# A hybrid block on one core: the first tile's products in fp32, TensorE active ahead of them, and transposes inside the preceding products

### What does this kernel compute?

```python
u    = rms_norm(h, attn_norm_g)                    # h: 1024 tokens x 1024, float32
proj = u @ w_in                                    # one projection, columns split:
sq, sk, sv, gq, gk, gv, gr, glr = split_cols(proj, IN_SIZES)
sb   = rms_norm(stick_breaking_attention(rms_norm(sq), rms_norm(sk), sv))   # 8 heads x 64
go   = rms_norm(gla_chunked(gq, gk, gv, log_g(glr))) * silu(gr)             # 4 heads
h    = h + concat(sb, go) @ w_out
v    = rms_norm(h, ffn_norm_g)
h    = h + hierarchical_moe(v, ...)                # 4 groups, then top 2 of 8 experts
```

### Which lines change?

Tile 0 gets a path of its own in unit 0: u is scaled in two halves, each half is turned and copied unsplit to `u_first` (in a part of `k_t` that is not yet in use), and eight fp32 products with the raw weights `win_raw` replace the 24 fp32r products. Tile 0's split into `u_h` and `u_l`, which later column groups need, is made from `u_first` in the loop step of tile 3. Twenty transposes of the identity stand at the head of TensorE's program. From tile 1 on, tile t + 1 is turned inside unit t, behind its fourth k step. ScalarE and VectorE run their steps in another order; x of tile 1 is loaded behind the first weight piece, the small q and k gains behind all of x, and tile 2's gain is applied on VectorE and not on GpSimd. SyncE waits for unit 0 before it loads piece 4, and GpSimd signals once more after the identity. In the diff, hunks that only declare names are left out.

```diff
--- before.py
+++ after.py
@@ -154,8 +155,12 @@
         k_dec = at("k_dec", R1 + 112 * KB, [P, TILES, 256])
         gq_t = at("gq_t", R1 + 120 * KB, [P, 2, T])
 
+        def by_pair(u):
+            return u[:, :, 0:P].rearrange("p (a b) n -> p a b n", b=2)
+
         x_in = [at(f"x_in{i}", R1 + (80 + 4 * i) * KB, [P, D]) for i in range(TILES)]
         u_row = [at(f"u_row{i}", R1 + (112 + 4 * i) * KB, [P, D]) for i in range(2)]
+        u_first = k_t[:, :, T - 2 * P:T]
         squares = at("squares", R1 + 120 * KB, [P, D])
         gain1 = at("gain1", R1 + 124 * KB, [P, D])
...
@@ -384,17 +390,18 @@
 
             load_x(0)
             sp_e.dma_start(gain1[:, :], attn_norm_g[0:1, :].partition_broadcast(P)).then_inc(gain_in, 16)
-            for m in range(WIN_RAW):
+            load_win(0)
+            load_x(1)
+            for m in range(1, WIN_RAW):
                 load_win(m)
-            load_x(1)
+            for t in range(2, TILES):
+                load_x(t)
             for r in range(2):
                 half = slice(SB_DIM * r, SB_DIM * (r + 1))
                 sp_e.dma_start(q_gain[half, :], sb_q_norm_g.rearrange("a d -> d a"),
                                allow_slow_non_contiguous=True).then_inc(kq_gain_in, 16)
                 sp_e.dma_start(k_gain[half, :], sb_k_norm_g.rearrange("a d -> d a"),
                                allow_slow_non_contiguous=True).then_inc(kq_gain_in, 16)
-            for t in range(2, TILES):
-                load_x(t)
             c = [0]
 
...
             def load(dst, src):
@@ -414,6 +421,7 @@
             load(router_w[:, :, N_GROUPS:LOGITS], router_expert_w[0].rearrange("(p k) n -> p k n", k=KT))
             load(router_gain[:, :], ffn_norm_g[0].rearrange("(p k) -> p k", k=KT))
             assert c[0] == N_CONSTS
+            sp_e.wait_ge(unit_done, 1)
             for m in range(WIN_RAW, 4 * len(GROUPS)):
                 sp_e.wait_ge(win_l_ready, m - WIN_RAW + 1)
...
@@ -560,7 +568,7 @@
                 return nc.gpsimd.affine_select(out=tile[:, :], in_=tile[:, :], compare_op=op, fill=fill, base=0,
                                                pattern=[[-sign, P]], channel_multiplier=sign)
 
-            triangle(ident, 1.0, ALU.not_equal, 1)
+            link(triangle(ident, 1.0, ALU.not_equal, 1))
             triangle(causal_neg, NEG, ALU.is_gt, 1)
             triangle(suffix, 0.0, ALU.is_gt, 1)
             link(triangle(before, 0.0, ALU.is_gt, -1))
@@ -580,7 +588,7 @@
 
 
             pool.wait_ge(gain_in, 16)
-            for t in range(2, TILES):
+            for t in range(3, TILES):
                 pool.wait_ge(square_done, t + 1)
                 nc.gpsimd.tensor_tensor(x_in[t][:, :], x_in[t][:, :], gain1[:, :], MUL).then_inc(x_gained, 1)
...
@@ -765,11 +773,41 @@
                 mm(ps, lh, rh, start=start, stop=False)
                 mm(ps, lh, rl, start=False, stop=False)
                 return mm(ps, ll, rh, start=False, stop=stop)
+            def warm_up():
+                pe.wait_ge(psmall, 3)
+                for _ in range(WARM):
+                    nc.tensor.transpose(bank[7][:, 0:P], ident[:, :], ident[:, :])
+
+            def turn_first():
+                rows = u_row[0][:, :].rearrange("p (d k) -> p k d", k=KT)
+                for half in range(2):
+                    if half:
+                        pe.wait_ge(u_ready, 1)
+                    else:
+                        pe.wait_ge(first_tile, FIRST_ROW)
+                    for k in range(4):
+                        last = nc.tensor.transpose(bank[half][:, P * k:P * (k + 1)], rows[:, 4 * half + k, :], ident[:, :])
+                    last.then_inc(first_tile if half == 0 else u_turned, 1)
+
+            def first_unit(between):
+                for k in range(KT):
+                    if k % 4 == 0:
+                        pe.wait_ge(first_tile, FIRST_COPIED + k // 4)
+                    if k % 2 == 0:
+                        pe.wait_ge(win_in[k // 2], 16)
+                    last = mm(bank[4], u_first[:, k // 2, P * (k % 2):P * (k % 2 + 1)], win_view(win_raw[k // 2], k // 2)[:, k % 2, :],
+                              start=k == 0, stop=k == KT - 1)
+                    if k == 4:
+                        between()
+                last.then_inc(unit_done, 1)
+
             def turn_u(t):
                 pe.wait_ge(u_ready, t + 1)
-                if t >= 2:
-                    pe.wait_ge(uh_ready, t - 1)
-                    pe.wait_ge(ul_ready, t - 1)
+                if t == 2:
+                    pe.wait_ge(first_tile, FIRST_COPIED + 1)
+                if t >= 3:
+                    pe.wait_ge(uh_ready, t - 2)
+                    pe.wait_ge(ul_ready, t - 2)
                 rows = u_row[t % 2][:, :].rearrange("p (d k) -> p k d", k=KT)
                 for k in range(KT):
                     last = nc.tensor.transpose(bank[2 * (t % 2) + k // 4][:, P * (k % 4):P * (k % 4 + 1)], rows[:, k, :],
@@ -786,18 +824,20 @@
                     else:
                         pe.wait_ge(unit_out, n - 2 - TILES + 1)
                 if c == 0:
-                    pe.wait_ge(uh_ready, t + 1)
-                    pe.wait_ge(ul_ready, t + 1)
+                    pe.wait_ge(uh_ready, t)
+                    pe.wait_ge(ul_ready, t)
+                if n == TILES:
+                    pe.wait_ge(first_tile, FIRST_LOW)
                 for k in range(KT):
                     m = 4 * c + k // 2
-                    if t == 0 and k % 2 == 0:
+                    if t == (0 if c else 1) and k % 2 == 0:
                         pe.wait_ge(win_l_ready, m + 1)
                     wh, wl = win_view(win_h[m % WIN_RING], m), win_view(win_l[m % WIN_RING], m)
                     last = three(bank[4 + n % 2][:, 0:width], u_h[:, k, tok], u_l[:, k, tok], wh[:, k % 2, :], wl[:, k % 2, :],
                                  start=k == 0, stop=k == KT - 1)
                     if t == TILES - 1 and k in (1, 3, 5):
                         last.then_inc(win_used, 1)
-                    if k == 4 and between is not None:
+                    if k == 3 and between is not None:
                         between()
                 last.then_inc(unit_done, 1)
 
@@ -836,14 +876,14 @@
                     last.then_inc(g_decay, 1)
 
 
+            warm_up()
             pe.wait_ge(fixed, 1)
-            turn_u(0)
-            unit(0, between=lambda: turn_u(1))
+            turn_first()
+            first_unit(between=lambda: turn_u(1))
             after_unit(0)
-            for t in range(2, TILES):
-                turn_u(t)
-                unit(t - 1)
-                after_unit(t - 1)
+            for t in range(1, TILES - 1):
+                unit(t, between=lambda: turn_u(t + 1))
+                after_unit(t)
             for n in range(TILES - 1, UNITS):
                 unit(n)
                 after_unit(n)
@@ -1209,6 +1249,19 @@
                         act.wait_ge(unit_done, TILES * (c + 1))
                 n = 2 * WIDTH[GROUPS[m // 4]]
                 A(win_h[m % WIN_RING][:, 0:n], win_raw[m % WIN_RAW][:, 0:n], ACT.Copy).then_inc(win_h_ready, 1)
+
+            def first_copy():
+                for half in range(2):
+                    if half:
+                        act.wait_ge(u_turned, 1)
+                    else:
+                        act.wait_ge(first_tile, FIRST_TURNED)
+                    A(u_first[:, 2 * half:2 * half + 2, :], bank[half].rearrange("p (a n) -> p a n", n=2 * P),
+                      ACT.Copy).then_inc(first_tile, 1)
+
+            def first_u_high():
+                act.wait_ge(first_tile, FIRST_COPIED + 1)
+                A(by_pair(u_h), u_first.rearrange("p a (b n) -> p a b n", n=P), ACT.Copy).then_inc(first_tile, 1)
 
             def u_high(t):
                 act.wait_ge(u_turned, t + 1)
@@ -1313,20 +1366,25 @@
 
             square_x(0)
             rstd_x(0)
-            split_win(0)
-            u_high(0)
-            for m in range(1, 4):
-                split_win(m)
+            first_copy()
             square_x(1)
             rstd_x(1)
+            split_win(0)
+            split_win(1)
+            u_high(1)
+            split_win(2)
             square_x(2)
+            rstd_x(2)
+            split_win(3)
             for t in range(2, TILES):
+                if t > 2:
+                    rstd_x(t)
+                drain(t - 2)
                 if t + 1 < TILES:
                     square_x(t + 1)
-                rstd_x(t)
-                u_high(t - 1)
-                drain(t - 2)
-            u_high(TILES - 1)
+                u_high(t)
+                if t == 3:
+                    first_u_high()
             for n in range(TILES - 2, UNITS):
                 drain(n)
                 if n == UNITS - 4:
@@ -1606,8 +1664,12 @@
             link(V.tensor_tensor(slot_rank[:, :], slot_rank[:, :], ident[:, :], MUL))
             link(V.reduce_sum(slot[:, :], slot_rank[:, :], axis=AX.X))
 
+            def first_u_low():
```

(50 more changed lines are left out.)

### What did one profiled run look like?

How to read it: one execution, slowest core, us unless ns; L and a number is a source line. 1 busy time by engine, 2 the same in 40 slices (tenths; PEclk the granted TensorE clock), 3 DMA queues, 4 the chain that set the end, 5 groups by cost and what they waited for, 6 DMA issues and landing times. The chain is left out here.

```text
span 1211.6 us, 17187 instructions
## 1 busy us (share of the span) xinstructions
PE 1169.9 (97%) x6164; PEld 959.6 (79%) x6164; DVE 857.9 (71%) x975; ACT 732.3 (60%) x894; POOL 289.8 (24%) x250
## 2 busy tenths in 40 slices
PE   6999999999999998999989999999999999999997
PEld 4898787877777777677877878888888888888886
DVE  6721212267656688677777999888988988898894
ACT  5632222266545594233356878888878788788873
POOL 3300000010000002133233334343434333232322
PEclk9999999999999999999989999999999999999999
DMA  8155433020000042366698999999999999999992
GB/s 268 45 181 219 159 145 113 1 62 10 28 17 18 19 156 87 124 207 238 225 337 323 323 383 399 377 385 393 379 381 399 379 375 397 380 372 389 397 372 53
DMA packets 71030, 288.18 MB, mean 238 GB/s; under 512 B 16225, under 2 KB 23410, under 8 KB 46403
## 3 DMA queue, kind: packets, MB, share of 16 engines
q1 hardware_dynamic: 51538, 238.30, 51.1%
q0 software_dynamic: 14064, 30.31, 9.0%
q10 hardware_dynamic: 5376, 18.88, 3.9%
HBM read 248.82 MB, written 54.80 MB: 251 GB/s over the span
## 5 line engine op out<-in xcount | busy, mean ns | idle before, releaser
L1603 DVE TENSOR_TENSOR ew_l<-raw,ew_h 128x2048 fp32r<-128x2048 f32 x192 | 430.5, 2282 | 0.0
L1422 ACT ACTIVATE ew_h<-raw 128x2048 fp32r<-128x2048 f32 x192 | 365.1, 1920 | 57.6 <-PE banks L767 47.0
L765 PE MATMUL banks<-ew_h,xb_h 128*128 128x512 f32 x520 | 206.2, 397 | 2.5 <-issue 1.6
L767 PE MATMUL banks<-ew_h,xb_l 128*128 128x512 f32 x520 | 203.1, 391 | 0.0
L766 PE MATMUL banks<-ew_l,xb_h 128*128 128x512 f32 x520 | 202.7, 390 | 0.0
L1731 DVE TENSOR_TENSOR_SCAN tails<-tails 128x512 f32<-128x512 f32 (+3 forms) x96 | 94.0, 1020 | 61.2 <-ACT tails L1388 61.1
L765 PE MATMUL banks<-win_h,u_h 128*128 128x512 f32 (+1 forms) x320 | 123.0, 384 | 2.8 <-DVE u_l L1603 2.5
L766 PE MATMUL banks<-win_l,u_h 128*128 128x512 f32 (+1 forms) x320 | 119.4, 373 | 0.0
L767 PE MATMUL banks<-win_h,u_l 128*128 128x512 f32 (+1 forms) x320 | 119.3, 373 | 0.0
L765 PEld LDWEIGHTS banks<-ew_h,xb_h 128*128 128x128 f32 x520 | 98.2, 189 | 22.6 <-issue 2.5
L767 PEld LDWEIGHTS banks<-ew_h,xb_l 128*128 128x128 f32 x520 | 97.8, 188 | 20.9
(11 more groups left out here) (248 smaller groups left out, 1980.1 us busy)
## 6 DMA issues: line engine op xcount, KB each, us to landing
raw<-in_expert_w_gate SPq DMA_DIRECT2D x64, 1024.0 KB, 7.8
raw<-in_expert_w_down SPq DMA_DIRECT2D x64, 1024.0 KB, 7.2
raw<-in_expert_w_up SPq DMA_DIRECT2D x64, 1024.0 KB, 7.9
rows_dram<-zero_rows ACTq DMA_DIRECT2D x8, 2048.0 KB, 7.3
win_raw<-in_w_in SPq DMA_DIRECT2D x16, 512.0 KB, 4.7
x_in<-in_x SPq DMA_DIRECT2D x8, 512.0 KB, 9.8
raw<-in_w_out SPq DMA_DIRECT2D x4, 1024.0 KB, 5.0
h_row<-in_x SPq DMA_DIRECT2D x8, 512.0 KB, 6.2
```

Of the source, the lines that this page charges most:

```text
L765: mm(ps, lh, rh, start=start, stop=False)
L767: return mm(ps, ll, rh, start=False, stop=stop)
L1422: A(ew_h[slot % SPLIT][:, :], raw[raw_slot][:, :], ACT.Copy).then_inc(ew_h_ready, 1)
L1603: return V.tensor_tensor(dst, src, high.bitcast(fp32), SUB)
```

### How long did it take before?

| what | value |
|---|---|
| median of three runs | 1214.05 us |
| the profiled execution, its own time | 1213.47 us |
| its span in the profile | 1211.6 us |
| TensorE busy (PE) | 1169.9 us, 97% |
| VectorE (DVE), ScalarE (ACT), GpSimd (POOL) busy | 857.9, 732.3, 289.8 us |
| TensorE busy, 0 to 72 us | 59.94 us |
| TensorE busy, 72 to 250 us | 177.84 of 178 us |
| TensorE busy, 650 to 1211 us | 551.96 of 561 us |

### What was expected?

TensorE was taken to bound the kernel almost throughout, fed tile by tile until about 24 us; 4.4 us gained at tile 2 less 0.4 us for stalls gave 4.0 us, so 1210.0 us, range 1207.6 to 1212.6.

### Faster or slower?

About level: a run takes 0.38% less time than it did.

The changed kernel takes 1209.51 us (median of 8 runs, 1208.66 to 1211.73) against 1214.12 us for the kernel before beside it (8 runs, 1212.1 to 1216.93): ratio 0.9962, 95% interval 0.995 to 0.9974, 4.6 us faster. The profiled execution took 1211.49 us.

The account below looks back on a forecast made before the run.

Parts of the forecast that it names:

- Tile 2's products: Second unit after tile 0's: start forecast near 25.5 us instead of 30.90 us, 4.4 us gained after tile 3's transposes, 1.0 us.
- moving the transposes: Transposes placed inside products: removes no TensorE time and leaves less room for the u split before the next tile.
- The fp32 term: Tile 0's products on TensorE: from about 9 us, eight fp32 products at 0.64 us are 5.1 us.
- The end near 17 us: Tile 0's fp32 products on TensorE, stretched by the weights' arrival, were to end near 17 us.
- a delay for the arrival of the weights: Tile 0's fp32 products: the weights' arrival was to stretch their 5.1 us to an end near 17 us.
- The limit ahead of tile 2: VectorE under tile 0's products: u rows, weight splits and tile 1's low half, 8.8 us from about 11 to 20 us.
- some 3 us of exchange with ScalarE: Behind VectorE's splits: tile 0's normalization and tile 3's mean, some 3 us, then tile 2's split, 2.5 us.
- The 0.4 us for stalls in later tiles: Tiles 3 to 7 and first_u's extra split: 0.4 us taken off the gain.
- the strongest way to slower: VectorE's loop per tile outlasts TensorE's 6.8 us; over 1 us stall in six tiles gives 1216.8 us; slower by over 0.2%: 0.05.
- The clock: Warm-up ahead of tile 0: should halve the 1.94 us of transposes and spare the products the low clock.

### Why was the prediction right, and where its steps were off?

**The main cause.** Tile 0's products on unsplit weights and the rest of the change, the new order of the queues in it, gain together what neither gains alone. TensorE multiplies tile 0 from 8.89 us on without waiting for a split, turns tile 1 in the middle of it (13.28 us), and VectorE and ScalarE make tile 1's halves and the weight splits meanwhile; tile 1's products start at 16.88 us instead of 24.10 us. With tile 0 put back through the splits and all else kept, the second column group's first product fell back from 65.84 to 69.99 us (70.49 us before the change). With the fp32 products alone on the kernel before, it came at 70.74 us: ScalarE reached tile 1 only behind the weight splits, and tile 2's row of u, which waited for GpSimd and was ready at 22.37 us, stood ahead of tile 1's low half on VectorE and of tile 1's products on TensorE. The warm-up is not the part that the fp32 products need: without it the changed kernel kept 3.64 of the 4.65 us.

**The total.** I forecast 1210.0 us and a gain of 4.0 us; it was 1209.51 us, 4.6 us less than before. Tile 2's products were forecast for 25.5 us and came at 25.54 us. From there the sum held: the 5.36 us at tile 2, less one tile's transposes that are still to come (28.40 to 29.20 us, 0.8 us), are 4.6 us, and 4.65 us are seen at the second column group. The forecast held that moving the transposes removes no TensorE time, and shifted the rest of the kernel as it stands; both fit.

**The fp32 term was mis-sized.** I took 0.64 us for one fp32 product from the products of the attention scores. But such a row is one of two that stand for a product, it runs from start to modelled end, and rows overlap; in the same measure the new products' rows have a mean of 0.60 us. At the full clock one row follows another after 0.43 us (weight loads at 14.61, 15.04, 15.46 and 15.89 us), so a product is 0.86 us, and eight are 6.9 us and not 5.1 us. With tile 1's transposes inside them, 0.9 us, they filled the time to 16.88 us. The end near 17 us still came out, because I had added a delay for the arrival of the weights that did not occur beyond 0.33 us: two errors that cancelled, which was luck. One fp32 product is 3.7 times the 0.23 us step of an fp32r product. The Trainium skill, FP8 and Floating Point Precision, section TensorE Precision Notes, puts true fp32 at four passes through the array; the trace agrees roughly.

**The limit ahead of tile 2 was named, and its sizes cancelled.** I had VectorE's splits end at about 20 us, then some 3 us of exchange with ScalarE, then 2.5 us for tile 2's split. The last weight split ended at 20.90 us. Behind it stood VectorE's mean for tile 0's normalization, for which ScalarE waited 1.65 us; ScalarE then ran the squares of tile 3 and started tile 2's high half only at 23.01 us, though tile 2 had been turned by 20.97 us. So the exchange took 2.1 us, and the split 2.4 us, to 25.40 us: 0.9 us too early and 0.9 us too long in the sum. TensorE waited 1.36 us for it.

**The 0.4 us for stalls in later tiles did not occur.** Tiles 2 to 7 start 6.86 to 6.89 us apart with no wait. VectorE's loop did not lengthen, as the strongest way to slower had it; its row of u took 0.76 us where it had mostly taken 2.7 us before, since GpSimd's multiplication no longer ran beside it.

**The clock.** I expected the warm-up to halve tile 0's transposes and spare the products the low clock. The transposes went from 1.94 to 1.29 us, and without the warm-up the second column group came 1.0 us later. But the twenty transposes alone on the kernel before made it slower, by 0.07% to 0.28%: the granted clock fell to half behind waits of 2.54 and 2.29 us. In the changed kernel it stayed at 1.00, and TensorE's longest wait in this stage was 1.36 us. That the shorter waits are the reason is not shown: with the transposes put back ahead of the products, TensorE waited 2.91 us and the clock stayed at 1.00 too. The clock is also part of what the splits cost: with tile 0 back through the splits and TensorE held active by transposes, 1.35 us of the 4.15 us came back, and up to about 2.5 us if the 1.1 us that those transposes overran is counted.

**Placing.** With the transposes put back ahead of the products, the second column group came 1.95 us later, since TensorE waited 2.91 us for tile 2's row; 0.36 us of it were there ahead of anything moved, as tile 0's transposes ran longer in that run. The forecast counted placing only as neutral work with less room; it was worth about 1.6 us there.

**What stays open.** The parts, taken out one at a time (warm-up, fp32 products, placing), cost 1.0, 4.15 and 1.6 to 1.95 us, which is more than the 4.65 us of the whole, so they overlap and no share belongs to one. How much the new load order and tile 2's gain on VectorE bring by themselves was not tried. The traces show what the second may be worth: from tile 2's scale to the end of its row of u it took 3.9 us before (18.89 to 22.76 us), behind and beside GpSimd, and 1.3 us after (18.44 to 19.76 us). The fp32 products alone slowed the kernel by 0.03% to 0.22%, at most 0.25 us of which is seen at the second column group; the rest was not traced.

### What carries over to other kernels?

At the head of a pipeline, a dearer product on operands as they arrive can beat a cheap one that waits for preparation, if the engines that prepare are ordered to work for the next tile in that time. Look at what stands ahead of the next tile's last input in each queue before counting the gain. The same warm-up was worth 1.0 us at the second column group where TensorE's work ran on behind it, and nothing where waits for other engines followed.

### What did the runs show of the hardware that I had not expected?

VectorE's row of u, 128x1024 in SBUF, takes 0.75 us alone and 2.7 us beside a GpSimd multiplication of the same size. First the changed kernel, then the kernel before with the fp32 products alone, from their timelines:

```profile
32.94 0.75 DVE L1723 TENSOR_SCALAR u_row<-x_in,row_rstd 128x1024 f32<-128x1024 f32 x1
```

```profile
33.48 2.40 POOL L591 TENSOR_TENSOR x_in<-x_in,gain 128x1024 f32<-128x1024 f32 x1 [4.98 <-ACT squares L1256]
...
33.77 2.67 DVE L1698 TENSOR_SCALAR u_row<-x_in,row_rstd 128x1024 f32<-128x1024 f32 x1
```

VectorE's ends at 36.44 us, 0.56 us behind GpSimd's end at 35.88 us, and GpSimd's took its usual 2.40 us: it looks like waiting for the whole of GpSimd's instruction, not like sharing. The Trainium skill, SBUF — State Buffer, section SBUF: two separate sides, says that these two engines take their shared port pair by an exclusive lock for a whole instruction, VectorE when it runs in a two-port mode or has two SBUF inputs; the trace agrees. VectorE's low halves, with one input from PSUM, were not held: in the changed kernel the pair at 24.11 us took 1.29 us beside GpSimd's multiplication (23.26 to 25.63 us), as long as the pair at 15.49 us with GpSimd idle.

The clock did rise on transposes alone: with the warm-up on the kernel before, tile 0's transposes took 1.12 us instead of 1.94 us behind twenty of the identity. The Trainium skill, TensorE: Matmul & The Clock Gate, section Part 4: PE-mode transpose, has transposes in TensorE's transpose mode not bring on the full clock; for these, which stand as MATMUL in the trace, the measurement is otherwise.

The granted clock reads 1.00 from the start in the kernel before, although its first product steps are 0.43 us (14.29 to 14.71 us) and later ones 0.23 us (24.41 to 24.64 us): until the first change in such a trace, the level has to be read from the steps.
